# Feed-forward up projection on the un-normed residual, with the norm factor put on each product ahead of the conv taps

## The diff under test

The up projection reads the residual times the gain vector `ffn_pre` only. ScalarE writes its high part and VectorE its residue, interleaved with the update of the residual. The squares and their sum over features come after the first up tile; the factor per token is ready in `rms` by the first taps. In each trip, VectorE multiplies each of the two products by the factor from PSUM into a new SBUF buffer `ffn_u`, and both ScalarE's scaling by the newest tap and VectorE's two older taps read that buffer instead of PSUM. Several semaphores elsewhere are merged into counting ones, with the same waits (left out here).

```diff
+        ffn_u = z1[:, 0:4, :].rearrange("p (a b) t -> p a b t", a=2)
...
             norm_pe(1, TX, 4)
-            norm_pe(2, TX, 0)
             pe.wait_ge(zeros_ready, 1)
+            pe.wait_ge(norm_mean, 2)
             zero_y()
...
-                    project(slot, psum[:, bank, 0:TX], TX, first=X_NORM2 if j + half == 0 else None).then_inc(tiles_used, 1)
+                    project(slot, psum[:, bank, 0:TX], TX, first=X_RAW2 if j + half == 0 else None).then_inc(tiles_used, 1)
+                    if j + half == 0:
+                        norm_pe(2, TX, 3)
...
             ffn_up(0, 0)
+            pe.wait_ge(norm_mean, 3)
...
+            def raw_low(k, gain):
+                if k % 2 == 0:
+                    dve.wait_ge(high_part, 4 * X_RAW2 + k // 2 + 1)
+                ins = dve.scalar_tensor_tensor(out=x_lo[:, k, 0:TX], in0=hx1[:, k, :], scalar=colv(gain, k, k + 1),
+                                               in1=x_hi[:, k, 0:TX].bitcast(F32), op0=ALU.mult, op1=ALU.subtract)
+                if k % 2:
+                    ins.then_inc(x_split, 1)
+
+            def norm_post(n, y, width, bank, gain, raw=None):
...
                     if k % 2:
                         ins.then_inc(norm_out, 1)
+                        if raw is not None and k >= 3:
+                            raw_low(k - 3, raw)
+                            raw_low(k - 2, raw)
+                if raw is not None:
+                    raw_low(KD - 2, raw)
+                    raw_low(KD - 1, raw)
...
-            norm_post(1, y1, TX, 4, "mix_post")
-            norm_pre(2, hx1, TX, 0, "ffn_pre")
-            low_norm(X_NORM2, TX)
+            norm_post(1, y1, TX, 4, "mix_post", "ffn_pre")
...
                     split_low(dve, B_FFN + (3 * j + 1 if j else 2) + half, i)
+                    if j + half == 0 and i is None:
+                        norm_scale(2, TX, 3)
+                    u = ffn_u[:, par, half, :]
+                    dve.wait_ge(tiles_used, trips(BODY, B_FFN + (3 * j - 1 + half if j else half) + 1))
+                    dve.tensor_tensor(u, psum[:, 2 * par + half, 0:TX], rms[:, 0:TX], ALU.mult).then_inc(ffn_normed, 1)
                     dve.wait_ge(ffn_scaled, trips(4, 2 * j + half + 1))
                     c = ffn_c[:, par, half, :]
                     for back in (1, 2):
-                        ins = dve.scalar_tensor_tensor(out=c[:, back:TX], in0=psum[:, 2 * par + half, 0:TX - back],
+                        ins = dve.scalar_tensor_tensor(out=c[:, back:TX], in0=u[:, 0:TX - back],
...
             norm_root_act(1, TX)
+            for k in range(KD):
+                if k % 2 == 0:
+                    act.wait_ge(norm_out, k // 2 + 1)
+                ins = act.activation(x_hi[:, k, 0:TX], hx1[:, k, :], ACT.Copy, scale=colv("ffn_pre", k, k + 1))
+                if k % 2:
+                    ins.then_inc(high_part, 1)
             norm_act(hx1, TX, lambda q: act.wait_ge(norm_out, q + 1))
-            norm_root_act(2, TX)
-            high_norm(X_NORM2, 1, TX)
...
                     split_high(act, B_FFN + (3 * j + 1 if j else 2) + half, i)
-                    act.wait_ge(tiles_used, trips(BODY, B_FFN + (3 * j + half if j else half + 1)))
-                    act.activation(ffn_c[:, par, half, :], psum[:, 2 * par + half, 0:TX], ACT.Copy,
+                    if j + half == 0 and i is None:
+                        norm_root_act(2, TX)
+                    act.wait_ge(ffn_normed, trips(4, 2 * j + half + 1))
+                    act.activation(ffn_c[:, par, half, :], ffn_u[:, par, half, :], ACT.Copy,
                                    scale=taps[:, par, 3 * half + 2:3 * half + 3]).then_inc(ffn_scaled, 1)
```

More of the change, by code:

```diff
@@ L264, in bass_transformer_pair @@
         zeros_ready = sem("zeros_ready")
+        ffn_normed = sem("ffn_normed")
         ffn_mid = sem("ffn_mid")
@@ L388, in bass_transformer_pair @@
         in2_copied = sem("in2_copied")
-        kk_inverse = sem("kk_inverse")
+        kk_formed = sem("kk_formed")
+        KK_RAW, KK_BOUND, KK_INVERSE, KK_UNIT = 1, 2, 3, 4
         kk_spread = sem("kk_spread")
-        kk_unit = sem("kk_unit")
-        gn_inverse = sem("gn_inverse")
         gn_spread = sem("gn_spread")
@@ L401, in bass_transformer_pair @@
         up_ready = sem("up_ready")
-        kk_raw = sem("kk_raw")
         kk_squares = sem("kk_squares")
         kk_sum = sem("kk_sum")
-        kk_mean = sem("kk_mean")
         kk_root = sem("kk_root")
@@ L432, in bass_transformer_pair @@
         cv_sum = sem("cv_sum")
-        cv_mean = sem("cv_mean")
+        cv_formed = sem("cv_formed")
+        CV_MEAN, CV_DIFF, CV_VARIANCE, CV_SCALED = 1, 2, 3, 4
+        gn_formed = sem("gn_formed")
+        GN_SQUARES, GN_VARIANCE, GN_INVERSE = 1, 2, 3
         cv_root = sem("cv_root")
@@ L436, in bass_transformer_pair @@
         gn_sum = sem("gn_sum")
-        gn_sq = sem("gn_sq")
-        gn_mean = sem("gn_mean")
         gn_root = sem("gn_root")
@@ L459, in bass_transformer_pair @@
         cv_squares = sem("cv_squares")
-        cv_diff = sem("cv_diff")
         score_sum = sem("score_sum")
-        cv_scaled = sem("cv_scaled")
         IN2_ROWS = [20, 21] + list(range(12, 16)) + list(range(8, 12)) + list(range(16, 20)) + list(range(8))
@@ L512, in tile_split @@
             return n % RING
-        X_NORM0, X_CMP, X_MIX, X_NORM2, X_NORM4, X_BRANCH, X_MERGED, X_RAW5, X_NORM5 = range(9)
+        X_NORM0, X_CMP, X_MIX, X_RAW2, X_NORM4, X_BRANCH, X_MERGED, X_RAW5, X_NORM5 = range(9)
         B_V = B_EXP + NE
@@ L884, in _ @@
                 if s == 10:
-                    pe.wait_ge(kk_inverse, 1)
+                    pe.wait_ge(kk_formed, KK_INVERSE)
                     head_spread(rms[:], 4, kk_spread)
@@ L888, in _ @@
                     pe.wait_ge(bonus_in, 1)
-                    pe.wait_ge(kk_unit, 1)
+                    pe.wait_ge(kk_formed, KK_UNIT)
                     for m in range(4):
@@ L1127, in _ @@
             conv_sum(0)
-            pe.wait_ge(gn_sq, 1)
+            pe.wait_ge(gn_formed, GN_SQUARES)
             head_sums(gn_s, 4, gn_sum)
@@ L1132, in _ @@
             conv_sum(1)
-            pe.wait_ge(gn_inverse, 1)
-            pe.wait_ge(cv_mean, 2)
+            pe.wait_ge(gn_formed, GN_INVERSE)
+            pe.wait_ge(cv_formed, CV_VARIANCE)
             head_spread(gn_s[:, 0, :], 4, gn_spread)
@@ L1290, in low_norm @@
                 low_x(s, lambda q: sq[:, 2 * q:2 * q + 2, 0:width])
-            def norm_post(n, y, width, bank, gain):
+            def raw_low(k, gain):
[6 more added lines that the diff above has]
+            def norm_post(n, y, width, bank, gain, raw=None):
                 norm_scale(n, width, bank)
@@ L1505, in _ @@
                 ins = dve.tensor_scalar(kk[:, m, :], k_z[:, m, :], colv("k_k", m, m + 1), None, ALU.mult)
-            ins.then_inc(kk_raw, 1)
+            ins.then_inc(kk_formed, 1)
             low(8)
@@ L1516, in _ @@
             dve.wait_ge(kk_sum, 1)
-            dve.tensor_scalar(rms[:], psum[:, 4, 0:T2], 1e-24, None, ALU.max).then_inc(kk_mean, 1)
+            dve.tensor_scalar(rms[:], psum[:, 4, 0:T2], 1e-24, None, ALU.max).then_inc(kk_formed, 1)
             low(10)
@@ L1521, in _ @@
             dve.wait_ge(kk_root, 1)
-            dve.reciprocal(rms[:], rms[:]).then_inc(kk_inverse, 1)
+            dve.reciprocal(rms[:], rms[:]).then_inc(kk_formed, 1)
             shift(9)
@@ L1532, in _ @@
             dve.wait_ge(kk_spread, 1)
-            dve.tensor_tensor(kk, psum[:, 4:8, 0:T2], kk, ALU.mult).then_inc(kk_unit, 1)
+            dve.tensor_tensor(kk, psum[:, 4:8, 0:T2], kk, ALU.mult).then_inc(kk_formed, 1)
             low(13)
             shift(11)
-            dve.wait_ge(kk_unit, 1)
+            dve.wait_ge(kk_formed, KK_UNIT)
             step(dve.tensor_tensor(b_vec, kk, a_gate, ALU.mult))
@@ L1669, in _ @@
                                           op0=ALU.mult, op1=ALU.add))
-            dve.tensor_tensor(gn_s, gn_d, gn_d, ALU.mult).then_inc(gn_sq, 1)
+            dve.tensor_tensor(gn_s, gn_d, gn_d, ALU.mult).then_inc(gn_formed, 1)
             dve.wait_ge(cv_sum, 1)
-            dve.tensor_scalar(rms[:], psum[:, 6, 0:T2], 1.0 / 512, None, ALU.mult).then_inc(cv_mean, 1)
-            dve.wait_ge(cv_mean, 1)
+            dve.tensor_scalar(rms[:], psum[:, 6, 0:T2], 1.0 / 512, None, ALU.mult).then_inc(cv_formed, 1)
+            dve.wait_ge(cv_formed, CV_MEAN)
             dve.tensor_tensor(conv_y, conv_y, rms[:].unsqueeze(1).to_broadcast([P, 4, T2]),
-                              ALU.subtract).then_inc(cv_diff, 1)
+                              ALU.subtract).then_inc(cv_formed, 1)
             dve.wait_ge(gn_sum, 2)
-            dve.tensor_scalar(gn_s[:, 0, :], psum[:, 4, 0:T2], 1.0 / HD, GN_EPS, ALU.mult, ALU.add).then_inc(gn_mean, 1)
+            dve.tensor_scalar(gn_s[:, 0, :], psum[:, 4, 0:T2], 1.0 / HD, GN_EPS, ALU.mult, ALU.add).then_inc(gn_formed, 1)
             split_low(dve, B_MID + 10)
             dve.wait_ge(gn_root, 1)
```

(22 more changed lines are left out.)

## The program it belongs to

```python
x = x + rms_norm(y, norm_mix_post[l])
h = rms_norm(x, norm_ffn_pre[l])
gu = causal_dwconv(h @ w_ffn_up[l], ffn_conv_w[l])      # 3 taps over tokens
g, up = jnp.split(gu, 2, axis=-1)
y = (jax.nn.gelu(g, approximate=True) * up) @ w_ffn_down[l]
x = x + rms_norm(y, norm_ffn_post[l])
```

## Where the time went without the edit

| what | number |
|---|---|
| profiled execution, its time and span | 1667.35 us, 1665.6 us |
| busy share TensorE / VectorE / ScalarE / GpSimd | 94% / 63% / 50% / 23% |
| chain that ended last: TensorE / issue / VectorE | 73% / 15% / 7% |
| last update of the residual begins (x8, 3.26 us) | 222.59 us |
| first matmul of the up projection | 236.91 us |
| first matmul of the first down tile | 250.38 us |
| last matmuls of the last down tile | about 428.1 us |

### Its profile

One profiled execution on the slowest core, in us unless ns is written; L12 is line 12 of the kernel. 1 busy time (PEld: TensorE's weight loads), 2 busy tenths in 40 slices (PEclk: granted clock), 3 DMA queues, 4 the chain that ended last, 5 costly groups with the idle time before them and its releaser, 6 DMA issues.

```text
span 1665.6 us, 33033 instructions
## 1 busy us (share of the span) xinstructions
PE 1557.3 (94%) x11920; PEld 1429.5 (86%) x11920; DVE 1053.6 (63%) x1803; ACT 840.9 (50%) x1445; POOL 390.5 (23%) x171
## 2 busy tenths in 40 slices
PE   5988879999699889979999999999999999999998
PEld 5975669999589888779999999999999888888886
DVE  3346356666566867365548898699999544444444
ACT  3446445555374322144446566667676444444444
POOL 1220112222114300012224323412212222222221
PEclk9988899999899878599999999999999999999999
DMA  6550125555234200034445555544443455555654
GB/s 217 187 171 7 53 75 189 183 183 185 73 121 152 102 2 2 2 102 142 160 136 176 176 176 185 178 142 136 139 138 140 154 188 188 187 186 184 187 187 150
DMA packets 66247, 234.86 MB, mean 141 GB/s; under 512 B 8216, under 2 KB 9256, under 8 KB 66176
## 3 DMA queue, kind: packets, MB, share of 16 engines
q1 hardware_dynamic: 65776, 232.31, 41.9%
q0 software_dynamic: 400, 1.59, 0.3%
HBM read 232.80 MB, written 1.06 MB: 140 GB/s over the span
## 4 chain that ended last, share of the span: by engine, by line
PE 73%; issue 15%; DVE 7%; ACT 2%; POOL 2%; DMA 0%; SPq 0%; POOLq 0%; DVEq 0%; ACTq 0%
PE psum L658 36%; PE psum L1231 21%; PE psum L672 4%; PE psum L1197 3%; PE psum L947 3%; DVE big L1468 2%; POOL w_lo L506 2%; DVE w_lo L506 1%; PE psum L1024 1%; PE psum L938 1%; PE psum L1169 1%; PE psum L646 1%; PE psum L1029 1%; DMA big<-rel 0%; PE psum L927 0%
## 5 line engine op out<-in xcount | busy, mean ns | idle before, releaser
L658 PE MATMUL psum<-x_hi,w_hi 128*128 128x256 f32 (+1 forms) x2192 | 631.3, 288 | 35.7 <-DVE x_lo L1286 16.5
L506 POOL TENSOR_TENSOR w_lo<-ring,w_hi 128x1024 fp32r<-128x1024 f32 x144 | 360.2, 2501 | 1166.0 <-ACT w_hi L492 1166.0
L658 PE MATMUL psum<-x_lo,w_hi 128*128 128x256 f32 (+1 forms) x2192 | 624.8, 285 | 0.0
L658 PE MATMUL psum<-x_hi,w_lo 128*128 128x256 f32 (+1 forms) x2192 | 620.8, 283 | 0.0
L492 ACT ACTIVATE w_hi<-ring 128x1024 fp32r<-128x1024 f32 x434 | 456.2, 1051 | 109.8 <-PE psum L658 68.1
L658 PEld LDWEIGHTS psum<-x_hi,w_hi 128*128 128x128 f32 x2192 | 417.3, 190 | 43.2 <-issue 29.6
L506 DVE TENSOR_TENSOR w_lo<-ring,w_hi 128x1024 fp32r<-128x1024 f32 x290 | 364.0, 1256 | 134.3 <-ACT w_hi L492 130.8
L658 PEld LDWEIGHTS psum<-x_hi,w_lo 128*128 128x128 f32 x2192 | 420.5, 192 | 0.0
L658 PEld LDWEIGHTS psum<-x_lo,w_hi 128*128 128x128 f32 x2192 | 418.3, 191 | 0.1
L1893 DVE TENSOR_TENSOR h_lo<-big,h_hi 128x256 fp32r<-128x256 f32 x128 | 68.6, 537 | 163.3 <-ACT h_hi L2265 163.3
L1231 PE MATMUL psum<-w_hi,h_hi 128*128 128x512 f32 x512 | 161.1, 395 | 0.0
(11 more groups left out here) (289 smaller groups left out, 1777.6 us busy)
## 6 DMA issues: line engine op xcount, KB each, us to landing
ring<-experts SPq DMA_DIRECT2D x256, 512.0 KB, 3.5
ring<-w_ffn SPq DMA_DIRECT2D x66, 512.0 KB, 3.6
ring<-w_in SPq DMA_DIRECT2D x46, 512.0 KB, 3.6
ring<-w_mid SPq DMA_DIRECT2D x24, 512.0 KB, 3.5
ring<-w_out SPq DMA_DIRECT2D x16, 512.0 KB, 4.2
ring<-w_q SPq DMA_DIRECT2D x16, 512.0 KB, 4.2
ring<-w_cmp SPq DMA_DIRECT2D x8, 512.0 KB, 3.7
big<-bias_rows POOLq DMA_DIRECT2D x1, 1536.0 KB, 8.7
```

The lines of the kernel that those rows point to most:

```text
L506: eng.tensor_tensor(w_lo[:, n % RING, :], ring[:, n % RING, :], w_hi[:, n % RING, :].bitcast(F32), ALU.subtract).then_inc(low_ready2 if n ...
L658: mm = pe.matmul(dst, w[:, slot, k * P:(k + 1) * P], x[:, k, t0:t0 + width], start=(n == 0), stop=(n == 3 * len(chunks) - 1))
```

## On the chip

Change in run time: +1.5%.

The changed kernel took 1698.05 us (median of four runs, 1692.2 to 1705.01); the kernel before took 1675.62 us in the same comparison. The ratio is 1.0154, 95% interval 1.0118 to 1.019: slower by about 26 us by the ratio, 22 us by the medians.

What follows compares the result with a forecast made beforehand. The prediction took TensorE to bound the loop at 8.5 us per trip and the change to close a 9.7 us cycle: about 23 us over twenty trips, less 2.3 at the start, +21 us, so 1697 us, range 1685 to 1712.

Steps and rivals of the forecast that it cites:

- Trips: Feed-forward loop: 1.2 us of TensorE idle per trip against 8.5 us, about 23 us over twenty trips.
- the cycle: Feed-forward loop: GpSimd, taps, residues, product, scale and copies wait on each other in a ring, summing to 9.7 us.
- the held pair of taps: First half's taps in each trip: two SBUF operands make them wait for GpSimd's end, 0.9 us behind it.
- The two VectorE residues: Two VectorE steps in each loop trip, put at 1.2 us each.
- the hold and the added product: Feed-forward loop: taps waiting for GpSimd, and new product and scale with handshakes (1.0 us), both in the 9.7 us sum.
- The start: Ahead of the loop: first projection near 226 us instead of 236.91, GpSimd's first down residue only about 2.3 us earlier.
- a lower clock as a risk: Loop trips: short TensorE gaps might lower the granted clock, making the kernel slower still; no size or chance given.
- The missing gain of 2.3 us: Start of the loop: GpSimd's first down residue was to come about 2.3 us earlier, subtracted from the loss.
- a loop term 2 us too high: Feed-forward loop: the forecast loss of about 23 us over twenty trips.

## Review

### Why the prediction was right, and which of its steps were off

**Main cause.** The change made VectorE's two older taps read SBUF twice (the normed product and the running sum) where they had read PSUM once and SBUF once. GpSimd's residue of the down tile is released by the same ScalarE copy that goes ahead of the first half's scaling, so the taps start while GpSimd runs, and they don't finish before it: 2.83 us under GpSimd, 1.00 us for the same instructions in the same trip without it. With the added product on the way, this closed a cycle of 9.55 us from one GpSimd residue to the next, where TensorE needed 8.5, and TensorE waited for GpSimd's residue in each trip from the fourth one on. With the product put back in place in its PSUM bank, and nothing else changed, the kernel took 1680.81 us, a ratio of 1.0039 to the kernel before, against 1.0154 for the whole change: the SBUF operand is worth about 19 us by the ratios. In the traces it is 15.6 us in twenty trips and 2.2 us behind them.

**Trips: right in kind, a little long.** The prediction summed the cycle to 9.7 us (its terms add up to 9.75) and took 1.2 us of idle TensorE in a trip and 23 us in twenty (twenty times 1.2 is 24). The trace has 9.55 and 1.05 (190.94 against 169.88 us for twenty), 21.1 us. The term that was most too long is the held pair of taps, 0.9 us behind GpSimd's end where 0.72 were measured: the pair ended 0.80 us after GpSimd did, and the next instruction started 0.08 us before that. The two VectorE residues took 1.14 us of the cycle each where 1.2 were put. Nor are the trips alike: from the third one on they take 9.54 us against 8.54, which makes 18.0 us in eighteen, and the first two together cost 3.1 us (19.30 against 16.21).

**Both conditions are needed.** The prediction put the hold and the added product on one cycle and did not price them apart. They were measured apart: held taps without the product (1.94 us long, the norm factor left out) ran at 0.9989 of the kernel before, the product without held taps at 1.0039, neither of the two at 0.997, and together they make 1.0154. So the hold cost time here only where, with the product, it closed a cycle longer than TensorE's trip of 8.5 us.

**The start: a step that failed.** The prediction let the first up projection start near 226 us, about 11 us earlier, and let GpSimd's first down residue come 2.3 us earlier. Behind the mixing norm's factor the projection started 8.1 us earlier (11.24 us against 19.35). TensorE also waits for the semaphore that declares the PSUM banks free, and VectorE raises that behind its whole update, so TensorE started at 236.52 us, when VectorE had come to the last two of its eight residues (236.38 us). GpSimd's residue came 30.45 us behind the factor, against 30.32 before: no gain. With the two increments moved ahead of the update the first matmul came 3.3 us earlier and GpSimd's residue 1.5 us. With the product and its handshake left out (and taps from PSUM) it came at 27.79 us: the new start does gain 2.5 us, and the two first products with their handshakes, which stand on the same chain, take 2.7.

**The clock at the start, which the prediction left out.** TensorE had been idle for 7.00 us ahead of the first up tile, and ran its 24 matmuls in 4.29 us at a granted clock of 0.64 (the first 13 took 0.41 us or more each, at the lower level, 1.2 GHz); in the kernel before it had been idle for 3.39 us, and they took 2.84 us at 1.00. The sum of the squares, and so the factor, waits behind them. Then TensorE idled 4.70 us ahead of the first down tile (1.83 us before), and from 258.2 to 263 us its granted clock was 0.50, with a matmul every 0.21 us instead of every 0.12. The prediction had named a lower clock as a risk, for the short gaps in the trips: there, with one gap of 0.6 to 0.9 us in each trip from 287 us on, the clock stayed at 1.00 from 264 to 447 us. It fell around the long waits at both ends instead. The first two trips of the variant without the product (TensorE idle 2.59 us ahead of the first down tile) took 17.70 us, between the 16.21 before and the 19.30 after; how much of either is the clock was not measured apart.

**A term left out.** The last trip has no up projection behind which its chain can hide. TensorE waited 2.85 us for the hidden residue there (0.86 before), and after that wait its granted clock was 0.50, the lower of the two levels, from 455.0 to 456.5 us, so the first matmuls of the last down tile took 0.41 us each instead of 0.28. From the 21st residue to the copy-out that is 2.2 us more (12.84 against 10.62 us): the last tile starts 0.9 us later behind that residue and takes 1.4 us longer. With the product back in its PSUM bank TensorE waited 1.96 us there, the tile ran at full clock, and the stretch took 10.62 us again.

The missing gain of 2.3 us and this 2.2 us were set against a loop term 2 us too high. That the total, 1697 predicted and 1698.05 measured, is closer than the steps are is luck.

**Beside the rule.** The Trainium skill, in "SBUF — State Buffer", section "Who interferes with whom", says: "A DVE instruction with two SBUF inputs contends with a GpSimd instruction that reads SBUF". The trace agrees: with both operands in SBUF the taps took 2.83 us under GpSimd's residue and 1.00 us without it, and with one operand back in PSUM they took 1.00 us inside GpSimd's 2.40. The section "Summary: rules for kernel authors" of the same page says that the second of the two to be issued is blocked until the first has finished. Here that shows in VectorE's residue, which takes 1.22 us alone: begun 1.26 us behind GpSimd's (kernel before) it ended 1.09 us after it, and begun 1.66 us behind it (product back in PSUM) it ended 1.08 us after it.

### What to carry to other kernels

Before a PSUM operand of a VectorE instruction is moved to SBUF, look in the timeline at what GpSimd does at that moment, and at whether one event releases both: here one copy did, and the two ran one after the other in every trip. Then follow the starts from one GpSimd instruction around to the next and compare the sum with the bottleneck engine's trip; the slack that VectorE had by its busy share (63% before) said nothing about this cycle. The product, which VectorE and ScalarE alone read, could stay in its PSUM bank, and that was the cheaper form (1.0039 against 1.0154). And where a chain is moved behind the first matmuls, look at the granted clock that these get after the wait ahead of them.

### What the runs showed beside that

VectorE's busy time includes the time in which GpSimd keeps it waiting: the taps' mean rose from 482 to 892 ns with no more work in them, as the groups of the two profiles show (before, then after).

```profile
L1420 DVE SCALAR_TENSOR_TENSOR big<-psum,big 128x255 f32<-128x255 f32 x88 | 42.4, 482 | 70.7 <-ACT big L2029 69.1
...
L1436 DVE SCALAR_TENSOR_TENSOR big<-big 128x255 f32<-128x255 f32 x88 | 78.5, 892 | 34.3 <-ACT big L2051 32.8
```

Once the taps were free of the hold it moved on to the next VectorE instruction with two SBUF operands (the residue, 1.82 us for 1.22), so in-place products bought back most of the loss and not all of it; the other part of what was left lay in the first two trips.
